# Second mixer: attention steps, the order inside a ScalarE step, heads and their root placed differently

**Trace summary.** One profiled execution on the slowest core, in us unless ns is written; L12 is line 12 of the kernel. 1 busy time (PEld: TensorE's weight loads), 2 busy tenths in 40 slices (PEclk: granted clock), 3 DMA queues, 4 the chain that ended last, 5 costly groups with the idle time before them and its releaser, 6 DMA issues. The chain is left out here.

```text
span 2881.4 us, 32544 instructions
## 1 busy us (share of the span) xinstructions
PE 2658.4 (92%) x12732; PEld 2104.3 (73%) x12732; DVE 1515.8 (53%) x1891; ACT 921.6 (32%) x1310; POOL 1120.7 (39%) x507
## 2 busy tenths in 40 slices
PE   6899999999998899999999998699999888699995
PEld 4677777788887677777788887587776667488884
DVE  7985434743435996435663333598544542532334
ACT  4232433322223332343322222343334432222221
POOL 3233333344433324333344443278721113244332
PEclk9999999999999899999999999799989988799998
DMA  4222222343334212222334332232211102123321
GB/s 159 59 59 85 68 79 88 100 149 117 116 120 131 59 59 74 82 68 81 110 121 140 127 124 74 95 93 74 83 53 47 44 22 88 52 95 102 95 87 37
DMA packets 226635, 253.40 MB, mean 88 GB/s; under 512 B 9040, under 2 KB 202960, under 8 KB 226256
## 3 DMA queue, kind: packets, MB, share of 16 engines
q1 hardware_dynamic: 226192, 251.18, 27.8%
q10 hardware_dynamic: 320, 0.52, 0.1%
HBM read 246.96 MB, written 4.19 MB: 87 GB/s over the span
## 5 line engine op out<-in xcount | busy, mean ns | idle before, releaser
L211 POOL TENSOR_TENSOR sb_w_lo<-sb_raw,sb_w_hi 128x1024 fp32r<-128x1024 f32 x404 | 982.7, 2444 | 1493.9 <-ACT sb_w_hi L206 1492.0
L232 PE MATMUL ps<-sb_a_hi,sb_w_hi 128*128 128x512 f32 x1472 | 608.8, 414 | 48.0 <-DVE sb_u L1044 26.6
L206 ACT ACTIVATE sb_w_hi<-sb_raw 128x1024 fp32r<-128x1024 f32 x404 | 422.9, 1056 | 619.7 <-PE ps L234 541.0
L233 PE MATMUL ps<-sb_a_lo,sb_w_hi 128*128 128x512 f32 x1472 | 591.7, 402 | 0.0
L234 PE MATMUL ps<-sb_a_hi,sb_w_lo 128*128 128x512 f32 x1472 | 591.0, 401 | 0.0
L232 PE MATMUL ps<-sb_b_hi,sb_w_hi 128*128 128x512 f32 x960 | 382.2, 398 | 10.1 <-PEq L183 4.3
L232 PEld LDWEIGHTS ps<-sb_a_hi,sb_w_hi 128*128 128x128 f32 x1472 | 283.2, 192 | 147.8 <-issue 32.0
L233 PE MATMUL ps<-sb_b_lo,sb_w_hi 128*128 128x512 f32 x960 | 381.1, 397 | 0.0
L234 PE MATMUL ps<-sb_b_hi,sb_w_lo 128*128 128x512 f32 x960 | 380.8, 397 | 0.0
L234 PEld LDWEIGHTS ps<-sb_a_hi,sb_w_lo 128*128 128x128 f32 x1472 | 282.3, 192 | 69.7
L233 PEld LDWEIGHTS ps<-sb_a_lo,sb_w_hi 128*128 128x128 f32 x1472 | 282.9, 192 | 65.8 <-issue 2.4
(11 more groups left out here) (339 smaller groups left out, 2960.5 us busy)
## 6 DMA issues: line engine op xcount, KB each, us to landing
sb_raw<-in_w_in_dram SPq DMA_DIRECT2D x148, 512.0 KB, 3.8
sb_raw<-in_w_ffn_in_dram SPq DMA_DIRECT2D x88, 512.0 KB, 5.1
sb_raw<-in_w_ff_dram SPq DMA_DIRECT2D x64, 512.0 KB, 3.9
sb_ada<-in_w_ada_dram SPq DMA_DIRECT2D x48, 512.0 KB, 4.3
sb_raw<-in_w_ffn_out_dram SPq DMA_DIRECT2D x44, 512.0 KB, 3.8
sb_raw<-in_w_mix_o_dram SPq DMA_DIRECT2D x16, 512.0 KB, 3.4
sb_raw<-in_w_conv_o_dram SPq DMA_DIRECT2D x8, 512.0 KB, 3.7
sb_raw<-in_w_attn_o_dram SPq DMA_DIRECT2D x8, 512.0 KB, 3.5
```

The source lines that it names most:

```text
L206: act.activation(w_hi[:, s, :], raw[:, s, :], ACT.Copy).then_inc(hi_done[s], 1)
L211: pool.tensor_tensor(w_lo[:, s, :], raw[:, s, :], w_hi[:, s, :].bitcast(F32), ALU.subtract)\
L232: pe.matmul(out, wh, hi, start=first and i == 0, stop=False)
L233: pe.matmul(out, wh, lo, start=False, stop=False)
```

**Old kernel.**

| what | value |
|---|---|
| profiled execution, its own time | 2883.49 us |
| its span | 2881.4 us |
| TensorE matmul busy | 2658.4 us (92%) |
| VectorE / ScalarE / GpSimd busy | 1515.8 / 921.6 / 1120.7 us |
| mean granted TensorE clock, whole span | 0.949 |
| 2140 to 2360 us (the attention steps): TensorE busy, clock | 192.83 of 220 us, 0.93 |
| 2366 to 2384 us and 2384 to 2395 us: clock | 0.58, 0.50 |
| VectorE at the start of wo,0, for each head: L2462, L2464, L2380 | 0.75, 0.69, 0.69 us |
| GpSimd's power for 32 columns (L272) | 5.43 us |
| matmul start to start, full clock | 0.23 us, so 2.8 us for a half unit |

**Computes.**

```python
def causal_diff_attention(q1, q2, k1, k2, v, lam):      # 8 heads, 4 blocks of 128 queries
    def one_block(args):
        def probs(qb, k):
            s = jnp.einsum('bqhd,bkhd->bhqk', qb, k) * scale
            s = jnp.where(mask[None, None], s, -jnp.inf)
            return jax.nn.softmax(s, axis=-1)
        a = probs(qb1, k1) - lam * probs(qb2, k2)
        return jnp.einsum('bhqk,bkhe->bqhe', a, v)
...
        u = jax.nn.silu(layer_norm(u, conv_ln_g[l], conv_ln_b[l]))
        y_conv = u @ conv_w_out[l] + conv_b_out[l]
...
        att = causal_diff_attention(q1, q2, k1, k2, v, lam)
        att = rms_norm(att, head_norm[l]) * (1.0 - lam_init)
        g_conv, g_att = jnp.split(jax.nn.sigmoid(gate_logits), 2, axis=-1)
        y = (g_conv * y_conv + g_att * y_att) @ w_o[l]
        x = x + g1 * rms_norm(y, post_norm1[l])
```

**Change tried.** Steps stand in 35 half units in a row, from the same first one, so the last is in cv,2, second half unit. ScalarE's step does its two copies first and the exponentials last. Each head is clipped and squared in a half unit of its own, heads 0 to 3 in cv,1 and 4 to 7 in cv,2. The sums of the squares, the root and the kept row move from the start of wo,0 to cv,3 (sums ahead of its second half unit). Four of the eight roundings of the convolution's product move from the end of ga,3 into the first half unit of cv,0.

```diff
-            _h = 3 + _i * (HALVES * (at2[("wo", 0)] - ITEM_AT) - 3) // N_STEPS
+            _h = 3 + _i
-        HEADS_AT = {at2[("cv", 0)]: (0, 1, 2, 3), at2[("cv", 1)]: (4, 5), at2[("cv", 2)]: (6,), at2[("cv", 3)]: (7,)}
+        HEADS_AT = {(at2[("cv", 1 + hd // HALVES)], hd % HALVES): hd for hd in range(HEADS2)}
# GpSimd
-                            if un == 2 * at2[("wo", 1)] + 1:
+                            if un == 2 * at2[("wo", 1)]:
                                 pool_rsqrt(pool, 2, width=32)
# TensorE: from the start of wo,0 into the half units of cv,3
+                                if gi == at2[("cv", 3)] and half == 1:
+                                    pe.wait_ge(squares, 3 * KD)
+                                    pe.wait_ge(o_hi, len(ITEMS2))
+                                    for item, (hd, n) in enumerate(ITEMS2):
+                                        ins = pe.matmul(ps[:, 4, item:item + 1], conv[:, hd, n * P:(n + 1) * P], ones[:, 0:1],
+                                                        start=True, stop=True)
+                                    ins.then_inc(sums_done, 1)
# ScalarE
                             def slot(i):
-                                if i < len(ITEMS2):
-                                    exps(i)
                                 if 2 <= i < len(ITEMS2) + 2:
                                     pt_copy(i - 2)
                                 if 3 <= i:
                                     o_copy(i - 3)
+                                if i < len(ITEMS2):
+                                    exps(i)
...
+                                if gi == at2[("cv", 0)] and half == 0:
+                                    for kt in range(4, KD):
+                                        prod_round(h_hi[:, kt, :], conv[:, kt, :], 0.5)
+                                if (gi, half) in HEADS_AT:
+                                    hd = HEADS_AT[gi, half]
+                                    act.wait_ge(clipped, hd + 1)
+                                    act.activation(conv[:, hd, :], conv[:, hd, :], ACT.Square, scale=1.0 / 16.0)\
+                                        .then_inc(squares, 1)
...
                             if gi == at2[("ga", 3)]:
-                                for kt in range(KD):
+                                for kt in range(4):
                                     prod_round(h_hi[:, kt, :], conv[:, kt, :], 0.5)
# VectorE: in the half units
+                                if gi == at2[("cv", 0)] and half == 0:
+                                    for kt in range(4, KD):
+                                        prod_rest(kt, conv[:, kt, :])
+                                if (gi, half) in HEADS_AT:
+                                    hd = HEADS_AT[gi, half]
+                                    dve.wait_ge(o_hi, NB * (hd + 1))
+                                    ts(conv[:, hd, :], att[:, hd, :], 2.0 ** 64, -2.0 ** 64, ALU.min, ALU.max)\
+                                        .then_inc(clipped, 1)
+                                    step.done(stt(ga[:, hd, :], ga[:, hd, :], 1.0, att[:, hd, :], ALU.add, ALU.mult))
+                            if gi == at2[("cv", 3)]:
+                                dve.wait_ge(sums_done, 4)
+                                step.done(ts(in_range, ps[:, 4, 0:32], 2.0 ** 120, None, ALU.is_lt))
+                                step.done(ts(rstd[:, 0:32], ps[:, 4, 0:32], 2.0 ** 120, 256.0 / VD, ALU.min, ALU.mult))
+                                cm.done(ts(rstd[:, 0:32], rstd[:, 0:32], EPS, None, ALU.add))
+                                dve.wait_ge(rstd_done, 3)
+                                tt(rstd[:, 0:32], rstd[:, 0:32], in_range, ALU.mult).then_inc(rstd_kept, 1)
                             if name == "ub":
...
                             if gi == at2[("ga", 3)]:
-                                for kt in range(KD):
+                                for kt in range(4):
                                     prod_rest(kt, conv[:, kt, :])
```

More of the change, by code:

```diff
@@ L2091, in _ @@
                             if name == "wo" and p == 0:
[L2093 to L2098, removed]
                                 pe.wait_ge(rstd_kept, 1)
@@ L2419, in _ @@
                                         combine(i - 1)
+                                if gi == at2[("cv", 0)] and half == 0:
+                                    for kt in range(4, KD):
+                                        prod_rest(kt, conv[:, kt, :])
+                                if gi == at2[("cv", 1)] and half == 0:
+                                    dve.wait_ge(prod_lo, KD)
+                                    emptied(dve, at2[("ga", 2)])
+                                    emptied(dve, at2[("ga", 3)])
+                                if (gi, half) in HEADS_AT:
[11 more added lines that the diff above has]
+                                tt(rstd[:, 0:32], rstd[:, 0:32], in_range, ALU.mult).then_inc(rstd_kept, 1)
                             if name == "ub":
@@ L2437, in _ @@
                             if gi == at2[("ga", 3)]:
-                                for kt in range(KD):
+                                for kt in range(4):
                                     prod_rest(kt, conv[:, kt, :])
[L2440 to L2451, removed]
-                            if gi == at2[("cv", 3)]:
[L2454 to L2459, removed]
+                            if gi == at2[("cv", 3)]:
                                 for hd in range(HEADS2):
```

**Predicted.** The prediction took TensorE to set the time, other engines mattering only where it waits for them. Seam 14, steps 13 and clock 6 us summed to 33, shaded to 31: 2848 us, range 2837 to 2861.

**After the run.** Change in run time: -1.2%.

| | before | after |
|---|---|---|
| median of the runs, us | 2879.64 | 2845.70 |
| ratio, 95% interval | | 0.9881, 0.9863 to 0.9898 |
| profiled execution, span, us | 2881.4 | 2843.1 |
| mean granted TensorE clock | 0.949 | 0.956 |
| first scores of the attention, us into the span | 2125.75 | 2124.19 |

The account below looks back on a forecast made before the run.

Parts of the forecast that it names:

- The steps of the attention: Attention steps: shorter waits for output copies gain 17 us, less 4 us for VectorE's crowding in cv,0; clock gains 6 us.
- with the copies first, only the exponentials remain in the way: ScalarE's step: exponentials about 3.7 us after the scores, against 2.8 us of matmuls plus values and transposes.
- The step on the seam: From cv,3 to wo,0: 23 us less there, about 9 us for the sums inside cv,3, net gain 14 us.
- The 2 us taken off for a lower clock in the seam: Sum of 33 us shaded to 31, as short idle pieces left in the seam may lower the clock.
- one head per half unit removes the second bunch: Attention steps: spreading the heads removes the bunch of four heads that one of the two longest waits follows.
- splitting the roundings halves the first: Attention steps: splitting the eight product roundings halves the bunch that one of the two longest waits follows.
- 0.93 in this stretch should rise: Attention steps: the clock falls behind each long wait, some 4 us each; a higher clock gains 6 us.
- The way to a slower kernel: No slack: each of 35 steps waits over 1 us longer for VectorE's maxima, 40 us, giving 2890 us; slower 0.03.

**Why the prediction was right, and where its steps were off.**

The prediction was 2848 us (2837 to 2861), the measured median 2845.70 us, 33.9 us below the kernel before. It was made by taking 31 us off 2878.67 us, the median of the three runs known then. The direction and the size hold; the terms inside are partly other than it said. They summed to 33 us, where the traces show 38.1 us for the attention and the stretch behind it. The medians are nearer, 33.9 us, since the traced execution of the kernel before was 3.9 us above its median, so the closeness of the number is in part luck.

The main cause of the measured outcome is the order of work in ScalarE's step. With the two copies put ahead of the exponentials, and nothing else changed, the kernel before went from 2878.14 to 2861.06 us (17.1 us; 20.2 us in the stretch from the first scores to the last product tile of wo,0); with that order undone the changed kernel went from 2845.70 to 2866.74 us (21.0 us; 22.8 us in that stretch). The copy's input is ready soon after TensorE's transposes, but it stood behind exponentials that waited for VectorE's maxima: in one step of the kernel with the order undone ScalarE was idle for 4.77 us, the last 3.9 of them with a copy due, and TensorE then waited 1.37 us. The Trainium skill says in "PSUM — Partial Sum Buffer", section "Engine vs sequencer instructions", that the queues of ScalarE, VectorE and GpSimd are strictly first in, first out. By that rule a ready copy can't pass a blocked exponential, and the trace of that kernel agrees: the copy ran at 2178.49 us, 5.6 us behind its transposes.

The steps of the attention were to gain 17 us from shorter waits, less 4 us for crowding on VectorE, and 6 us from the clock: 19 us. The mechanism "with the copies first, only the exponentials remain in the way" is right. The size was too small: with the sums put back alone, so that this stretch holds no sums, it was 24.4 us shorter than before (240.21 to 215.80 us, from the first scores to the last matmul of cv,3). The prediction left 8 us of waits; 12.7 us were left, now of the transposes for the combined probabilities, which VectorE makes behind the next item's maxima. 3.4 us of them, in six heads, follow an operation of VectorE that took 1.44 instead of 0.17 us while GpSimd split weights, which the prediction did not count.

The step on the seam (from the last matmul of cv,3 to the last product tile of wo,0), 23 us less there and 9 us for the sums inside cv,3, so 14 us net, came out close: 24.1 us less (44.17 to 20.10), sums of 9.08 us, and a cost of 10.4 us in the stretch ahead for the sums and the slower matmuls behind them, so 13.7 us net. The 2 us taken off for a lower clock in the seam were not needed: it stood at 1.00 from 2350 to 2371 us. But its reason was only half of it. With sums and root put back to the start of wo,0 the changed kernel was only 3.4 us slower (2849.12 us), 6.3 us in the stretch. The seam had already lost 7.4 us of its 24.1 without the move, which the trace shows at the heads: each is clipped and squared in a half unit of its own, the last one in cv,2 and not behind cv,3, so that 3.84 us of wait ahead of the sums went and the sums took 10.53 us instead of 13.78.

The step "one head per half unit removes the second bunch" was undersized, since it counted one wait of 4.9 us and some 4 us of clock. With the heads bunched again the changed kernel took 2860.56 us, 14.9 us more: about 9 us in the steps and 7 us behind them, at the sums and the matmuls after them. The undone parts add up to 45 us from the first scores to the last product tile of wo,0 (22.8 for the order, 15.9 for the heads, 6.3 for the sums) against 38.1 us in all, so they overlap.

The step that missed is "splitting the roundings halves the first" bunch. It gained nothing: the wait went from 5.16 to 4.32 us and stood one half unit later. With only the copies moved in the kernel before, all eight roundings in their old place, it was already 4.34 us, and with all eight together again the changed kernel took 2843.73 us, no slower than with the split (2845.70 us), and waited 2.88 us there. The four remainders moved to cv,0 still push VectorE's next maxima back, and the first of them met GpSimd's split of a weight unit: it took 2.39 us where the others took 0.69 us, 1.70 us of the 4.32. All eight together met no such split, and TensorE's waits around them were 3.31 us, against 4.96 us with the split roundings. Without the meeting these 4.96 us would have been about 3.3 us, an estimate from these rows, so the split would have moved the wait even then and saved next to nothing.

The gain from the clock, 6 us by "0.93 in this stretch should rise", is seen in the records, though no run isolates its price. At full clock a matmul of the groups starts 0.23 us behind the last one. From the first scores to the end of cv,3 those that start more than 0.38 us apart, with no wait between, fell from 50 to 24, which saves 5.0 us, and the scores took 43.1 instead of 44.9 us. Over the attention steps, with the columns stretch, length, busy time of TensorE, its weight load, VectorE, ScalarE and GpSimd, clock, DMA share and GB/s, the kernel before shows:

```profile
2140.00:2360.00 220.00, 192.83 (x800) 135.62 (x800) 106.03 (x255) 90.27 (x227) 44.93 (x19) 0.93 0.13 41
```

The same view of the kernel after:

```profile
2138.00:2350.00 212.00, 199.19 (x890) 146.91 (x891) 126.44 (x262) 92.59 (x230) 53.18 (x21) 0.96 0.14 43
```

The clock rose from 0.93 to 0.96 of full speed although the second stretch now holds the sums.

The way to a slower kernel that the prediction named, a step in every half unit that leaves no slack, shows where the copies are not put first, though with 6 us and not the 40 us of waits that it named: the kernel before with its steps in a row, and nothing else, took 2887.77 us against 2881.70 us, and waited 28 times for an output copy instead of 19 times. With the copies first the same row of steps lets heads and sums be moved ahead of the seam; what the row is worth by itself there was not run.

The order's 22.8 us can be followed further. The listed waits of TensorE at values products and transposes differ by 14.0 us between the changed kernel with the order undone (26.7 us) and as it is (12.7 us). A matmul's row is 0.40 us long while the next one starts 0.23 us behind it, so some 0.17 us of idle time is covered by each last row ahead of a wait, about 3 us for the 17 waits more. The clock accounts for most of the rest: matmuls of the groups that start more than 0.38 us apart number 58 with the order undone and 24 as it is, which costs 6.7 us. Together that is 24 us, one more than measured. What stays open is how much of the gain the heads' places have without the move of the sums, as no run changes them alone.

**What to carry to other kernels.**

In an engine that works strictly in order, put first in each step what is ready already and what others wait for, and last what has to wait itself; look for an engine that idles while an operation whose input is there stands behind a blocked one. A bunch of operations that looks small beside the engine's idle share still costs once it stands between a wait and its answer, and cutting it in two pays only if both parts stand where nobody waits; look also at what GpSimd does when the moved part starts. Before a serial chain at a seam is moved, ask which late input starts it: here 7.4 us of the seam's gain came without the move, and the move itself gave 6.3 us net in the trace and 3.4 us by the medians.

**What the runs showed of the hardware that was not expected.**

The granted clock fell while TensorE was busy without a gap. The kernel after, during its 64 one-column products for the sums (2331.85 to 2340.93 us) and the matmuls behind them; the columns are stretch, length, busy time of TensorE, weight load, VectorE, ScalarE and GpSimd, clock, DMA share, GB/s:

```profile
2332.00:2336.00 4.00, 4.00 (x39) 4.00 (x38) 1.88 (x2) 0.00 (x0) 0.85 (x1) 1.00 0.00 0
2336.00:2341.00 5.00, 5.00 (x29) 5.00 (x29) 0.00 (x0) 0.00 (x0) 0.00 (x0) 0.58 0.00 0
2341.00:2343.00 2.00, 2.00 (x5) 1.59 (x6) 0.56 (x3) 0.00 (x0) 1.25 (x1) 0.50 0.00 0
```

TensorE's rows fill all of these stretches, and the clock goes from 1.00, the level of 2.4 GHz, to 0.50, that of 1.2 GHz. The same products come 0.10 us apart at the start and 0.2 us apart at the low level, and a matmul behind them needs 0.43 us instead of 0.23 us. The Trainium skill, in "TensorE: Matmul & The Clock Gate", section "What's actually happening", has the clock follow how busy the array has been. The fall behind idle time agrees with it (clock 0.76 from 2282 to 2296 us in the kernel after, behind the wait of 4.32 us); for the sums the busy time in the records, whose ends are modelled for matmuls, doesn't tell it alone.

VectorE's operations were stretched while GpSimd split weights. In the kernel after one product remainder took 2.39 us (2274.52 to 2276.91 us) and seven took 0.69 us; GpSimd's weight split ran from 2273.97 to 2276.36 us. In six heads a scaling of 128x2 elements took 1.44 us instead of 0.17 us beside such a split, and TensorE waited 0.57 us behind each. With only the copies moved in the kernel before, three heads met a split in this way, with the same 1.43 to 1.45 us and 0.56 to 0.58 us.

GpSimd's power on 32 columns took 5.43 us in the kernel before and in the kernel after, a serial piece: TensorE waited for it in the first, and in the second it ran behind matmuls.
